# Eight shares of the last expert through six PSUM banks, and a second pair of buffers for its outputs, in a hybrid decoder step on one core

## The chip, the core and the metric

The kernel runs on one core of a Trainium2 chip. The metric is device time in microseconds (us) of one execution. Five engines work side by side and meet by semaphores: TensorE (PE, matrix products into PSUM; PEld is its weight load), VectorE (DVE), ScalarE (ACT), GpSimd (POOL) and SyncE (SP, which issues most DMAs). PSUM is the accumulator memory: 8 banks of 128 x 512 fp32.

## The reference, cut to what matters

Two layers of a decoder run for 256 prompt tokens and 8 x 4 sample tokens, 288 tokens in all, with D_MODEL = 1024, and D_FF = 3584. The second layer ends with a mixture of eight experts, of which each token uses two. After it come a gated residual and a last RMSNorm:

```python
def _moe(h, w_router, b_router, w_gu, w_down):
    ...
    out = jnp.zeros_like(h)
    for e in range(N_EXPERTS):
        out = out + combine[..., e:e + 1] * _swiglu(h, w_gu[e], w_down[e])
    return out

x = x + g2 * f
y = _rmsnorm(x, p['g_norm_final'])
```

## The kernel before, in words

The layers run one after the other. The experts come last but for the residual, the norm, the turning of the result and its stores. Each expert takes 42 weight tiles of 128 x 2048. ACT and DVE split each tile into a high and a low part (`whi`, `wlo`), and PE multiplies high by high, high by low and low by high.

An expert works on 128 slots. `gather` picks the tokens that the router sent to it (a product with the 0/1 matrix `Dm`), `turn_gathered` turns them, and ACT and DVE split them into `XTh` and `XTl`. Tiles 0 to 27 give the gate and up products, tiles 28 to 41 the down product, which fills banks 6 and 7 of `ps` with 128 slots x 1024 outputs, 512 in each bank.

Those outputs go back to the tokens as follows. `y_hi(h)` (ACT, L1012) scales half h (bank 6 + h) by the slots' routing weights and writes its high part to `ysh`. `y_lo(g, h)` (DVE, L1725) writes the rest to `ysl`. `share(g, c)` (PE, L2433 and L2434) multiplies 128 of these outputs, chunk c of 8, with the scatter matrix `DT` and gives 128 x 288, and `add_share(g, c)` (DVE, L1720) adds that to chunk c of `yacc` (which lies on `hT`). Chunks 0 to 3 come from half 0, chunks 4 to 7 from half 1.

For the first seven experts all this is issued between the weight tiles of the next expert, inside a loop that each engine runs eight times. For the last expert it stands behind the loop, alone. There the order on each engine is fixed by the code:

- PE issues `share` for c = 0 to 7. Each one but the first waits for `s_share_added`, since chunks 0 to 3 all go to bank 6 (bank 7 still holds half 1), and chunks 4 to 7 go to banks 6 and 7 in turn.
- ACT runs `y_hi(0)`, waits for `s_share_done` of four shares, and runs `y_hi(1)`, because both halves use the one buffer `ysh`.
- DVE runs `y_lo(…, 0)`, four additions, `y_lo(…, 1)`, four additions.

Then DVE and PE wait until the eighth chunk is added, and each engine meets a branch (DVE L1783, PE L2513, ACT L1057): code for a second round of experts follows, which is jumped over when no expert has more than 128 tokens, as here. Behind the jump DVE adds the gated residual (L1178, L1181, L1183), ACT squares it (L804), PE sums the squares with a matrix of ones (L1808, the norm), DVE scales by the reciprocal (L1790, L1793), PE turns the result (L2396), ACT and DVE copy it out of PSUM (L1067, L1800), and SP stores it (L700).

Of the kernel before, what the change touches and what calls it, by code (L numbers as in the profile page):

```python
# [16 lines left out]
F32 = mybir.dt.float32  # L17
# [3 lines left out]
ALU = mybir.AluOpType  # L21
ACT = mybir.ActivationFunctionType
# [6 lines left out]
NTOK = SEQ + NB * NT  # L29
HD = 64  # L30
FF = 3584
NE = 8
# [54 lines left out]
def trunk(nc, A, O):  # L87
    with ExitStack() as ctx:
# [6 lines left out]
        ps = ctx.enter_context(nc.psum_tensor("ps", [128, 8, 512], F32))  # L95
# [15 lines left out]
        ysh = moe_sb("ysh", [128, 512])  # L111
        ysl = moe_sb("ysl", [128, 512])
        Dm = moe_sb("Dm", [128, 3, 128])
        DT = moe_sb("DT", [128, NTOK])
# [196 lines left out]
        peb = small[:, 44:46]  # L311
        warm = small[:, 60:61]
        ROW_ORDER = (0, 2, 4, 1, 3, 5)
        mx4, sm4 = smp[:, 296:300], smp[:, 300:304]

        s_slot = [sem(f"s_slot{i}") for i in range(RING)]
# [442 lines left out]
        def _(a):  # L759
# [251 lines left out]
            def y_hi(h):  # L1011
                a.activation(ysh[:], ps[:, 6 + h, :], ACT.Identity, scale=slotw).then_inc(s_y_hi, 1)  # L1012

            def experts(rnd):
                B = (NE + 1) * rnd
                a.wait_ge(s_round_clear, rnd + 1)
                gathered(B)
                gathered_hi(B)
                with a.Fori(0, NE) as e0:
                    e = e0 + NE * rnd  # L1020
                    for i in range(TILES_E):
                        wait_expert_tile(a, e, i)
                        for p in range(2):
                            c0 = HALF * p
                            a.wait_ge(s_tile_done, e * (2 * TILES_E) + (2 * (SPLIT_AT_M + i - SPLIT) + p + 1))
                            a.activation(whi[:, i % SPLIT, c0:c0 + HALF], ring[:, (T_MOE + i) % RING, c0:c0 + HALF], ACT.Copy  # L1026
                                         ).then_inc(s_split_hi, 1)
                        if i == 2:
                            a.wait_ge(s_tile_done, e * (2 * TILES_E) + 2 * SPLIT_AT_M)
                            y_hi(0)  # L1030
                        if i == 10:
                            a.wait_ge(s_share_done, (e0 + B) * 8 + 4)
                            y_hi(1)
                        if i == 36:
                            gathered(e0 + (B + 1))
                        if i == 38:
                            gathered_hi(e0 + (B + 1))
                        if i % 4 == 2 and 6 <= i <= 30:
                            j = (i - 6) // 4
                            a.wait_ge(s_tile_done, e * (2 * TILES_E) + 2 * (SPLIT_AT_M + 4 * j + 4))  # L1040
                            if j:
                                a.wait_ge(s_eact_ready, e * 7 + j)
                            a.activation(siluM[:], ps[:, 2 * (j % 2), :], ACT.Silu).then_inc(s_silu_ready, 1)
                        if i % 4 == 2 and 10 <= i <= 34:
                            j = (i - 10) // 4
                            a.wait_ge(s_eact_turned, e * 7 + (j + 1))
                            a.activation(actTh[:, 4 * j:4 * j + 4, :], ps[:, 4 + j % 2, :].rearrange("p (k s) -> p k s", k=4),
                                         ACT.Copy).then_inc(s_eactT_hi, 1)
                a.wait_ge(s_tile_done, (NE * rnd + NE) * (2 * TILES_E) + 2 * SPLIT_AT_M)
                y_hi(0)  # L1050
                a.wait_ge(s_share_done, (B + NE) * 8 + 4)
                y_hi(1)

            a.wait_ge(s_count_ready, 1)
            c = a.value_load(cnti[0:1, 0:1], min_val=0, max_val=NTOK)
# [15 lines left out]
        def _(v):  # L1071
# [646 lines left out]
            def add_share(g, c):  # L1718
                v.wait_ge(s_share_done, g * 8 + (c + 1))
                v.tensor_tensor(yacc[:, c, :], yacc[:, c, :], ps[:, 6 if c < 4 else 6 + c % 2, 0:NTOK], ALU.add  # L1720
                                ).then_inc(s_share_added, 1)

            def y_lo(g, h):
                v.wait_ge(s_y_hi, g * 2 + (h + 1))
                v.scalar_tensor_tensor(out=ysl[:], in0=ps[:, 6 + h, :], scalar=slotw, in1=ysh[:].bitcast(F32),  # L1725
                                       op0=ALU.mult, op1=ALU.subtract).then_inc(s_y_lo, 1)

            def experts(rnd):
                L = 2 if rnd else 1
                B = (NE + 1) * rnd  # L1730
                base = {0: 0, 1: 9, 2: 27}[rnd]
                if rnd:
                    v.wait_ge(s_gather_ready, 9 * rnd)
                    v.wait_ge(s_share_added, 8 * B)
                    v.memset(ps[:, 6:8, :], 0.0)
                    v.memset(slotw, 0.0)
                    v.memset(DT[:].bitcast(F32), 0.0).then_inc(s_round_clear, 1)
                    matrices(rnd, 0, base, B)
                gathered_lo(B)
                with v.Fori(0, NE) as e0:  # L1740
                    e = e0 + NE * rnd
                    for i in range(TILES_E):
                        for p in range(2):
                            c0 = HALF * p
                            v.wait_ge(s_split_hi, e * (2 * TILES_E) + (2 * (SPLIT_AT_M + i) + p + 1))
                            v.tensor_tensor(wlo[:, i % SPLIT, c0:c0 + HALF], ring[:, (T_MOE + i) % RING, c0:c0 + HALF],  # L1746
                                            whi[:, i % SPLIT, c0:c0 + HALF].bitcast(F32), ALU.subtract).then_inc(s_lo_ready, 1)
                        if i == 2:
                            y_lo(e0 + B, 0)
                        if 7 <= i <= 10:  # L1750
                            add_share(e0 + B, i - 7)
                        if i == 10:
                            y_lo(e0 + B, 1)
                        if 13 <= i <= 16:
                            add_share(e0 + B, i - 9)
                        if i == 19:
                            v.wait_ge(s_weights_turned, e + 1)
                            v.tensor_scalar(DT[:], ps[:, 7, 0:NTOK], 0.0, None, ALU.is_gt)
                            v.tensor_reduce(slotw, ps[:, 7, 0:NTOK], AX, ALU.add).then_inc(s_scatter_ready, 1)
                            matrices(rnd, e0 + 1, e0 * L + (base + L), e0 + (B + 1))  # L1760
                        if i == 38:
                            gathered_lo(e0 + (B + 1))
                        if i % 4 == 2 and 6 <= i <= 30:
                            j = (i - 6) // 4
                            v.wait_ge(s_silu_ready, e * 7 + (j + 1))
                            if j >= 2:
                                v.wait_ge(s_eact_turned, e * 7 + (j - 1))
                            v.tensor_tensor(actM[:, j % 2, :], siluM[:], ps[:, 2 * (j % 2) + 1, :], ALU.mult
                                            ).then_inc(s_eact_ready, 1)
                        if i % 4 == 2 and 10 <= i <= 34:  # L1770
                            j = (i - 10) // 4
                            v.wait_ge(s_eactT_hi, e * 7 + (j + 1))
                            v.tensor_tensor(actTl[:, 4 * j:4 * j + 4, :], ps[:, 4 + j % 2, :].rearrange("p (k s) -> p k s", k=4),
                                            actTh[:, 4 * j:4 * j + 4, :].bitcast(F32), ALU.subtract).then_inc(s_eactT_lo, 1)
                y_lo(B + NE, 0)
                for c in range(DC):
                    if c == 4:
                        y_lo(B + NE, 1)
                    add_share(B + NE, c)
                v.wait_ge(s_share_added, 8 * (B + NE + 1))  # L1780

            experts(0)
# [21 lines left out]
        def _(pe):  # L1804
# [622 lines left out]
            def share(g, c):  # L2427
                if c % 4 == 0:
                    pe.wait_ge(s_y_lo, g * 2 + (c // 4 + 1))
                if c:  # L2430
                    pe.wait_ge(s_share_added, g * 8 + (c if c < 5 else c - 1))
                out = ps[:, 6 if c < 4 else 6 + c % 2, 0:NTOK]
                pe.matmul(out, ysh[:, 128 * (c % 4):128 * (c % 4) + 128], DT[:], start=True, stop=False)  # L2433
                pe.matmul(out, ysl[:, 128 * (c % 4):128 * (c % 4) + 128], DT[:], start=False, stop=True).then_inc(s_share_done, 1)  # L2434

            def experts(rnd):
# [68 lines left out]
                                                    start=first and k == 0, stop=last and k == 27)  # L2505
                            ins.then_inc(s_tile_done, 1)
                for c in range(DC):
                    share(B + NE, c)
                pe.wait_ge(s_share_added, 8 * (B + NE + 1))

            c_ = pe.value_load(cnti[0:1, 0:1], min_val=0, max_val=NTOK)
# [91 lines left out]
```

## Time and profile before

| | us |
|---|---|
| median of the 3 runs before | 1997.77 |
| lowest and highest of them | 1997.26, 2001.41 |
| the profiled execution's own time | 2004.52 |
| its span, from the first to the last instruction | 2002.8 |
| busy in the span: PE, DVE, ACT | 1876.5, 1407.4, 1103.2 |

The profile is of one execution, so its durations are to be set against its own 2004.52 us. The span is from the first instruction to the last; the rest lies around it. PE is busy 94% of the span, with a mean granted clock of 0.958 of full speed. "Idle before" in a row is the time for which the engine stood before the instruction, with what ended it. A start time in a row is counted from the span's start.

### The profile page before, as it was taken

The numbers are of one execution on the slowest core, as the hardware profiler recorded it, in microseconds if no ns is written. First come the engines' busy times: TensorE is split into PE (matmuls) and PEld (weight loads), VectorE is DVE, ScalarE is ACT, GpSimd is POOL, SyncE is SP. The second block draws the span as 40 slices with busy tenths as digits, with TensorE's granted clock in tenths as the row PEclk, the third lists the DMA queues.
The fourth block names the chain that finished last, engine by engine and source line by source line (L and its number), as shares of the span: only waits on it lengthen the run. The fifth ranks groups of instructions, "written<-read, shape, count | busy, mean of one in ns | idle before, by whom it ended". The sixth has DMA issues, their size and how long they took to land.

```text
span 2002.8 us, 33164 instructions
## 1 busy us (share of the span) xinstructions
PE 1876.5 (94%) x11935; PEld 1546.5 (77%) x11935; DVE 1407.4 (70%) x1944; ACT 1103.2 (55%) x1319; POOL 51.6 (3%) x95
## 2 busy tenths in 40 slices
PE   4889999869899999898999999999999999999996
PEld 3556666557899999897788888888888888888884
DVE  2433358552534434566998989989899898998985
ACT  2332225421332233433687778877788777887773
POOL 2100020020000000000000000000000000000000
PEclk9889979998999999998899999999999999999997
DMA  9666630186789874351799999999999999999990
GB/s 275 225 233 215 205 126 12 40 278 182 279 316 336 302 256 164 123 168 66 257 350 354 343 355 358 351 352 342 355 356 351 348 348 354 357 351 350 348 335 25
DMA packets 236650, 537.74 MB, mean 268 GB/s; under 512 B 13916, under 2 KB 34756, under 8 KB 236422
## 3 DMA queue, kind: packets, MB, share of 16 engines
q1 hardware_dynamic: 230114, 511.18, 71.9%
q0 software_dynamic: 5744, 24.85, 3.7%
q8 instruction: 66, 1.08, 0.2%
q10 hardware_dynamic: 692, 0.35, 0.1%
q14 instruction: 34, 0.28, 0.0%
HBM read 533.31 MB, written 11.35 MB: 272 GB/s over the span
## 4 chain that ended last, share of the span: by engine, by line
PE 87%; DVE 5%; SPq 2%; DMA 2%; issue 1%; ACT 1%; ACTq 0%; DVEq 0%; PEldq 0%
PE ps L2504 15%; PE ps L2468 10%; PE ps L2470 10%; PE ps L2469 10%; PE ps L1808 7%; PE ps L2274 6%; PE ps L2276 6%; PE ps L2275 6%; DMA ring<-in_w_ada 2%; PE ps L2416 2%; PE ps L1914 2%; PE ps L2003 2%; PE ps L2005 1%; PE ps L2004 1%; PE ps L2452 1%
## 5 line engine op out<-in xcount | busy, mean ns | idle before, releaser
L1746 DVE TENSOR_TENSOR wlo<-ring,whi 128x1024 fp32r<-128x1024 f32 x672 | 800.0, 1221 | 77.9 <-ACT whi L1026 46.5
L1026 ACT ACTIVATE whi<-ring 128x1024 fp32r<-128x1024 f32 x672 | 711.1, 1062 | 218.3 <-PE ps L2470 130.8
L2468 PE MATMUL ps<-whi,XTh 128*128 128x512 f32 x896 | 355.3, 397 | 3.0 <-DVE wlo L1746 3.0
L2470 PE MATMUL ps<-whi,XTl 128*128 128x512 f32 x896 | 350.7, 391 | 0.0
L2469 PE MATMUL ps<-wlo,XTh 128*128 128x512 f32 x896 | 350.3, 391 | 0.0
L1528 DVE TENSOR_TENSOR flo<-ring,fhi 128x2048 fp32r<-128x2048 f32 x42 | 96.2, 2292 | 164.6 <-ACT fhi L787 164.6
L2470 PEld LDWEIGHTS ps<-whi,XTl 128*128 128x128 f32 x896 | 168.8, 188 | 36.6
L2468 PEld LDWEIGHTS ps<-whi,XTh 128*128 128x128 f32 x896 | 168.8, 188 | 36.1 <-issue 3.4
L2469 PEld LDWEIGHTS ps<-wlo,XTh 128*128 128x128 f32 x896 | 169.0, 189 | 32.2
L787 ACT ACTIVATE fhi<-ring 128x2048 fp32r<-128x2048 f32 x42 | 80.3, 1914 | 155.3 <-PE ps L2276 155.2
L2504 PE MATMUL ps<-whi,actTh 128*128 128x512 f32 x448 | 141.3, 396 | 0.0
L2274 PE MATMUL ps<-hTh,fhi 128*128 128x288 f32 x448 | 134.9, 301 | 5.8 <-DVE hTl L1155 5.8
L2504 PE MATMUL ps<-wlo,actTh 128*128 128x512 f32 x448 | 138.4, 390 | 0.0
L2504 PE MATMUL ps<-whi,actTl 128*128 128x512 f32 x448 | 138.1, 390 | 0.0
L2276 PE MATMUL ps<-hTh,flo 128*128 128x288 f32 x448 | 132.8, 296 | 0.0
L2275 PE MATMUL ps<-hTl,fhi 128*128 128x288 f32 x448 | 132.8, 296 | 0.0
L2504 PEld LDWEIGHTS ps<-wlo,actTh 128*128 128x128 f32 x448 | 84.1, 188 | 18.0
L2504 PEld LDWEIGHTS ps<-whi,actTl 128*128 128x128 f32 x448 | 84.1, 188 | 17.9
L2504 PEld LDWEIGHTS ps<-whi,actTh 128*128 128x128 f32 x448 | 81.7, 188 | 18.0 <-issue 2.9
L2274 PEld LDWEIGHTS ps<-hTh,fhi 128*128 128x128 f32 x448 | 84.9, 190 | 9.0 <-issue 9.0
L2275 PEld LDWEIGHTS ps<-hTl,fhi 128*128 128x128 f32 x448 | 84.9, 190 | 0.0
L2276 PEld LDWEIGHTS ps<-hTh,flo 128*128 128x128 f32 x448 | 84.9, 189 | 0.0
(386 smaller groups left out, 2808.1 us busy)
## 6 DMA issues: line engine op xcount, KB each, us to landing
ring<-in_w_moe_gu SPq DMA_DIRECT2D x224, 1024.0 KB, 7.0
ring<-in_w_moe_down SPq DMA_DIRECT2D x112, 1024.0 KB, 7.2
ring<-in_w_ada SPq DMA_DIRECT2D x48, 1024.0 KB, 6.3
ring<-in_w_ff_gu SPq DMA_DIRECT2D x28, 1024.0 KB, 7.5
ring<-in_w_ff_down SPq DMA_DIRECT2D x14, 1024.0 KB, 5.3
ring<-in_cache_sel_kv SPq DMA_DIRECT2D x96, 128.0 KB, 2.4
ring<-in_w_conv_in SPq DMA_DIRECT2D x12, 1024.0 KB, 5.0
ring<-in_w_nsa_in SPq DMA_DIRECT2D x10, 1024.0 KB, 7.0
```

What stands on the lines that cost most here:

```text
L787: a.activation(fhi[:, i % SPLIT_F, :], ring[:, ffn_at[i] % RING, :], ACT.Copy).then_inc(s_split_hi, 2)
L1026: a.activation(whi[:, i % SPLIT, c0:c0 + HALF], ring[:, (T_MOE + i) % RING, c0:c0 + HALF], ACT.Copy).then_inc(s_split_hi, 1)
L1528: v.tensor_tensor(flo[:, i % SPLIT_F, :], ring[:, ffn_at[i] % RING, :], fhi[:, i % SPLIT_F, :].bitcast(F32), ALU.subtract).then_inc(s_lo_r ...
L1746: v.tensor_tensor(wlo[:, i % SPLIT, c0:c0 + HALF], ring[:, (T_MOE + i) % RING, c0:c0 + HALF], whi[:, i % SPLIT, c0:c0 + HALF].bitcast(F32) ...
L1808: return pe.matmul(out, l, r, start=(k == 0), stop=(k == n - 1), **kw)
L2274: pe.matmul(out, hi, xh, start=first, stop=False)
L2275: pe.matmul(out, hi, xl, start=False, stop=False)
L2276: return pe.matmul(out, lo, xh, start=False, stop=last)
L2468: pe.matmul(out, XTh[:, kc, :], hi, start=kc == 0, stop=False)
L2469: pe.matmul(out, XTh[:, kc, :], lo, start=False, stop=False)
L2470: ins = pe.matmul(out, XTl[:, kc, :], hi, start=False, stop=kc == 7)
L2504: ins = pe.matmul(ps[:, 6 + h, :], a_[:, k, :], w_[:, kk, 512 * h:512 * h + 512], start=first and k == 0, stop=last and k == 27)
```

## The change

The last expert's tail is written apart from the other seven's. Half 1 gets buffers of its own for its high and low parts: the first 512 columns of `XTh` and `XTl`, which hold gathered tokens that nobody reads at that point (the gather for a ninth expert). ACT takes half 1 right behind half 0. DVE takes both low parts and then makes the eight additions. PE writes chunks 0 to 7 to banks 2, 3, 4, 5, 6, 7, 2, 3. Chunks 6 and 7 wait until chunks 0 and 1 have been added. Both ACT and DVE wait for `s_xt_lo`, which says that the last gather's low parts are written.

```diff
+        SHARE_BANK = (2, 3, 4, 5, 6, 7, 2, 3)
+        ylast = [(ysh[:], ysl[:])] + [tuple(x[:, 0:4, :].rearrange("p c s -> p (c s)") for x in (XTh, XTl))]
...
                 y_hi(0)
-                a.wait_ge(s_share_done, (B + NE) * 8 + 4)
-                y_hi(1)
+                a.wait_ge(s_xt_lo, 2 * (B + NE + 1))
+                a.activation(ylast[1][0], ps[:, 7, :], ACT.Identity, scale=slotw).then_inc(s_y_hi, 1)
...
                 y_lo(B + NE, 0)
+                v.wait_ge(s_xt_lo, 2 * (B + NE + 1))
+                v.wait_ge(s_y_hi, (B + NE) * 2 + 2)
+                v.scalar_tensor_tensor(out=ylast[1][1], in0=ps[:, 7, :], scalar=slotw, in1=ylast[1][0].bitcast(F32),
+                                       op0=ALU.mult, op1=ALU.subtract).then_inc(s_y_lo, 1)
                 for c in range(DC):
-                    if c == 4:
-                        y_lo(B + NE, 1)
-                    add_share(B + NE, c)
+                    v.wait_ge(s_share_done, (B + NE) * 8 + (c + 1))
+                    v.tensor_tensor(yacc[:, c, :], yacc[:, c, :], ps[:, SHARE_BANK[c], 0:NTOK], ALU.add).then_inc(s_share_added, 1)
...
                 for c in range(DC):
-                    share(B + NE, c)
+                    if c % 4 == 0:
+                        pe.wait_ge(s_y_lo, (B + NE) * 2 + (c // 4 + 1))
+                    if c >= 6:
+                        pe.wait_ge(s_share_added, (B + NE) * 8 + c - 5)
+                    yh, yl = ylast[c // 4]
+                    out = ps[:, SHARE_BANK[c], 0:NTOK]
+                    pe.matmul(out, yh[:, 128 * (c % 4):128 * (c % 4) + 128], DT[:], start=True, stop=False)
+                    pe.matmul(out, yl[:, 128 * (c % 4):128 * (c % 4) + 128], DT[:], start=False, stop=True).then_inc(s_share_done, 1)
```

On DVE, from the end of the experts' loop (`ysl` is the low part) to the branch around the second round, before:

```order
L1740 COMPARE_AND_BRANCH
L1725 SCALAR_TENSOR_TENSOR ysl<-ps,route,ysh 128x512 [waits s_y_hi]
L1720 TENSOR_TENSOR hT<-hT,ps 128x288 [waits s_share_done] x4
L1725 SCALAR_TENSOR_TENSOR ysl<-ps,route,ysh 128x512 [waits s_y_hi]
L1720 TENSOR_TENSOR hT<-hT,ps 128x288 [waits s_share_done] x4
L1783 COMPARE_AND_BRANCH [waits s_share_added]
```

and in the changed kernel, on the same engine in the same place:

```order
L1742 COMPARE_AND_BRANCH
L1727 SCALAR_TENSOR_TENSOR ysl<-ps,route,ysh 128x512 [waits s_y_hi]
L1780 SCALAR_TENSOR_TENSOR XTl<-ps,route,XTh 128x512 [waits s_y_hi,s_xt_lo]
L1784 TENSOR_TENSOR hT<-hT,ps 128x288 [waits s_share_done] x8
L1788 COMPARE_AND_BRANCH [waits s_share_added]
```

The second low part moved ahead of all eight additions, which now stand in one row; no instruction was added or dropped.

On PE, the shares of chunks 2 to 7 behind the loop (`DT` is the scatter matrix), before:

```order
L2433 MATMUL ps<-DT,ysh 128x288 [waits s_share_added]
L2434 MATMUL ps<-DT,ysl 128x288
L2433 MATMUL ps<-DT,ysh 128x288 [waits s_share_added]
L2434 MATMUL ps<-DT,ysl 128x288
L2433 MATMUL ps<-DT,ysh 128x288 [waits s_share_added,s_y_lo]
L2434 MATMUL ps<-DT,ysl 128x288
L2433 MATMUL ps<-DT,ysh 128x288 [waits s_share_added]
L2434 MATMUL ps<-DT,ysl 128x288
L2433 MATMUL ps<-DT,ysh 128x288 [waits s_share_added]
L2434 MATMUL ps<-DT,ysl 128x288
L2433 MATMUL ps<-DT,ysh 128x288 [waits s_share_added]
L2434 MATMUL ps<-DT,ysl 128x288
```

and the same six chunks in the changed kernel:

```order
L2519 MATMUL ps<-DT,ysh 128x288
L2520 MATMUL ps<-DT,ysl 128x288
L2519 MATMUL ps<-DT,ysh 128x288
L2520 MATMUL ps<-DT,ysl 128x288
L2519 MATMUL ps<-DT,XTh 128x288 [waits s_y_lo]
L2520 MATMUL ps<-DT,XTl 128x288
L2519 MATMUL ps<-DT,XTh 128x288
L2520 MATMUL ps<-DT,XTl 128x288
L2519 MATMUL ps<-DT,XTh 128x288 [waits s_share_added]
L2520 MATMUL ps<-DT,XTl 128x288
L2519 MATMUL ps<-DT,XTh 128x288 [waits s_share_added]
L2520 MATMUL ps<-DT,XTl 128x288
```

The matmuls are the same in number and shape; of the seven waits for an addition only the last two are left, and they are for additions six places back.

## Rows read from the trace of the kernel before

**Rows 1.** The page's chain that ended last, by engine and by line.

```profile
PE 87%; DVE 5%; SPq 2%; DMA 2%; issue 1%; ACT 1%; ACTq 0%; DVEq 0%; PEldq 0%
PE ps L2504 15%; PE ps L2468 10%; PE ps L2470 10%; PE ps L2469 10%; PE ps L1808 7%; PE ps L2274 6%; PE ps L2276 6%; PE ps L2275 6%; DMA ring<-in_w_ada 2%; PE ps L2416 2%; PE ps L1914 2%; PE ps L2003 2%; PE ps L2005 1%; PE ps L2004 1%; PE ps L2452 1%
```

**Rows 2.** The chain in order of time, 1940 to 2003: start, us, what.

```profile
1949.94 19.07 PE ps L2504 x84
...
1969.04 0.69 ACT ysh L1012
...
1969.76 0.76 DVE ysl L1725
...
1970.57 0.40 PE ps L2433
...
1971.14 0.47 DVE hT L1720
...
1971.65 0.40 PE ps L2433
...
1972.72 0.61 PE ps L2433
...
1974.12 0.61 PE ps L2433
...
1975.00 0.70 ACT ysh L1012
...
1975.72 0.76 DVE ysl L1725
...
1976.53 0.61 PE ps L2433
...
1979.29 0.47 DVE hT L1720
...
1979.78 0.06 DVEq L1783
1979.85 2.96 issue
...
1984.56 6.58 PE ps L1808 x16
```

**Rows 3.** The timeline, 1960 to 2003: start, us, instruction [idle before].

```profile
1977.41 0.93 DVE L1720 TENSOR_TENSOR hT<-hT,ps 128x288 f32<-128x288 f32 x2 [0.94 <-PE ps L2434]
...
1978.57 0.44 PE L2433 MATMUL ps<-DT,ysh 128*128 128x288 f32 x1
...
1978.81 0.44 PE L2434 MATMUL ps<-DT,ysl 128*128 128x288 f32 x1
```

**Rows 4.** The line of the low parts, all 18: ns min/median/max.

```profile
L1725 DVE SCALAR_TENSOR_TENSOR ysl<-ps,route,ysh x18: 744/745/752, 969.5 to 1975.7; 128x512 fp32r<-128x512 f32 x18
```

**Rows 5.** The timeline of PE, 1858 to 1868, a share inside the loop.

```profile
1863.37 0.29 PE L2433 MATMUL ps<-DT,ysh 128*128 128x288 f32 x1
1863.50 0.29 PE L2434 MATMUL ps<-DT,ysl 128*128 128x288 f32 x1
```

**Rows 6.** PE by stretches: length, busy (instructions), granted clock, DMA share, GB/s.

```profile
1970.50:1972.40 1.90, 1.06 (x4) 1.00 0.00 0
1972.70:1975.00 2.30, 1.69 (x4) 0.50 0.00 0
...
1984.50:1989.50 5.00, 4.94 (x11) 0.50 0.00 0
1989.50:1991.20 1.70, 1.63 (x7) 0.99 0.00 0
...
1996.40:1999.70 3.30, 3.30 (x18) 0.50 0.51 184
```

**Rows 7.** DMA queues from 1979.5 to 1983: packets, MB, share.

```profile
q8 instruction: 1, 0.02, 1.7%
q14 instruction: 1, 0.01, 0.9%
```

## The prediction

> **What bounds the kernel now.** I read the page's chain first, and the reader is to see there that PE's matmuls make up 87% of what the end hangs on, most of it in the dense and expert products [rows 1]. The diff touches none of those; it touches only what stands behind the experts' loop. So the second view is the chain in order of time over the last 60 us, and the question is how much of it lies between the last expert matmul and the branch behind the shares. The last products of L2504 end at 1949.94 + 19.07 = 1969.01 [rows 2]. The branch L1783 starts at 1979.78 [rows 2]. Between the two, from ACT's start at 1969.04 to 1979.78, the chain goes from ACT to DVE to PE to DVE, eight times over, and never has two engines busy for long: 10.74 us in which every step waits for the one before. That is the stretch to work on; nothing in it waits for a DMA.
>
> The third view is the timeline, for what these steps cost where they follow each other without a wait, and the fourth is the granted clock by stretches, because PE leaves full clock inside this tail: 1.00 (2.4 GHz) up to 1972.4, then 0.50 (1.2 GHz) [rows 6], after PE had been busy 1.06 us of 1.90 there.
>
> **The change part by part.** The change removes work from no engine. It takes waits away, so the sum is made as a new chain from 1969.04, in the profiled execution.
>
> 1. ACT's first half: 0.69 us from 1969.04; DVE's first low part from 1969.76 for 0.76, to 1970.52 [rows 2]. Both unchanged.
> 2. ACT's second half. Before, it waits for share 3 and runs 1975.00 to 1975.70 [rows 2]. Now it stands right behind the first. Its wait for `s_xt_lo` is over long before, since the gather it speaks of came with tile 38 of the loop. It runs from about 1969.75 to 1970.45, beside DVE's 1969.76 to 1970.52, so it costs nothing. If that cover went (if ACT and DVE could not read two banks of PSUM together), it would cost at most its own 0.70; behind it on ACT is only a branch, and ACT has nothing on the chain until the squares of the residual.
> 3. DVE's second low part moves ahead of the additions: 0.745 us [rows 4]. The 18 of this line lie within 744 to 752 ns, so buffer and bank do not matter. It runs 1970.54 to 1971.29. Share 0 on PE (0.40 from 1970.57, second matmul, first addition able to start at 1971.14 [rows 2]) lies beside it. So the first addition is 1971.31 instead of 1971.14: +0.17 us on the path. Queued behind the low part are all eight additions, and the branch behind them.
> 4. Eight additions in a row. Two that follow each other took 0.93, that is 0.467 each [rows 3]. Eight: 3.74 us, 1971.31 to 1975.05, if PE keeps ahead.
> 5. PE ahead of DVE? At full clock the two matmuls of a share start 0.13 apart [rows 5], so a share takes 0.26 against an addition's 0.467. At half clock they start 0.24 apart [rows 3], so 0.48 a share. In the first case PE is never waited for; chunks 6 and 7 wait for additions 0 and 1 (1971.78, 1972.25), and are done before 1973, where DVE wants them at 1974.1 and 1974.6. In the second the eighth share would be done at 1970.57 + 0.85 + 7 x 0.48 = 1974.8, and the last addition would end at 1975.3. I take the first, since the rows give full clock up to 1972.4 [rows 6]; the other end is +0.25.
> 6. The extra waits on DVE and ACT are for semaphores long since set. The nearest rows are the 0.02 to 0.05 us holes between linked rows of the chain; 0 to 0.1 us, I take 0.
>
> New end of the last addition: 1975.05 instead of 1979.76 (1979.29 + 0.47 [rows 2]): 4.71 us earlier in that execution.
>
> What follows moves along with it. DVE and PE both wait at the branch for the eighth addition. The 2.96 us that DVE then stands, and which the chain calls issue, come behind DVE's own branch at 1979.78 [rows 2]; in that stretch one packet each goes over the two instruction queues [rows 7], so I read it as code that is fetched once the jump is taken, and it moves with the jump. If it were bound to a fixed moment instead, the sum would be near zero: the second rival below. By the Trainium skill (Runtime: NRT & Kernel Launch, "Instruction fetch mechanics") a taken branch to code that is not loaded holds the engine until that code is fetched; by that rule the wait begins at the branch and shifts whole.
>
> The one term that does not carry over to the timed runs is the clock. In the profiled execution PE fell to half clock at chunk 2. A share with its addition took 1971.65 - 1970.57 = 1.08 at full clock, and 1974.12 - 1972.72 = 1.40 at half [rows 2, 6]. This fall came right at the start of the thin stretch; where it comes later, chunks 2 and 3 cost the old kernel 2 x 0.32 = 0.64 less, and it loses less by its waits. So the gain has the ends 4.1 and 4.7 from this alone. With +0.25 of step 5 and 0.1 of step 6 the bounds are 3.75 and 4.75. I take 4.4, a middle between the row's 4.7 and the 4.1, as the fall may lie anywhere in that stretch.
>
> Set against the medians: the profiled execution took 2004.52, of which 2002.8 are the span; that would become 2000.1. It is 6.75 us above the median of the timed runs, 1997.77, and 3 us above their highest. No view shows the tails of the timed runs. Their instructions are the same, and but for the clock's fall I have no reason for other differences there, so I take the difference over: 1997.77 - 4.4 = 1993.4 us.
>
> **Rivals.**
>
> The clock takes part of it back. PE is now idle from about 1973 until the norm, some 7 us where it had 1979.3 to 1984.56 before. The norm's 16 matmuls took 6.58 [rows 2]: 11 of them in 5.00 us at half clock, the rest in 1.6 at full [rows 6]. All at half clock they would take 16 x 0.45 = 7.2, 0.65 more; the turning at the end was mostly at half clock already (18 in 3.30 us [rows 6]) and has little to lose. With the mid gain of 4.4 that leaves 3.75: 1994.0 us. For it: the fall has to be made good anew after each idle stretch, as the trace shows at 1989.5. Against: the clock was at half when the norm began in the old kernel too, so the start is the same and only the moment of recovery differs, which may as well come sooner (5.3 us for the norm at 0.33 each, a gain of 1.3).
> The Trainium skill says that a kernel which cycles through PSUM banks can leave the PE idle often enough between groups that its clock swings and throughput falls (TensorE: Matmul & The Clock Gate, "A second HAM failure mode: psum-queue depth-cycling"). The trace has the clock swing already with one bank.
> With the shares at half clock as well, step 5's second case, the gain is 4.4 - 0.65 - 0.25 = 3.5, and the time 1994.3 us; I count that in with this rival.
>
> The code fetch is a fixed moment, not the jump's. Then DVE stands 7 us instead of 3 and the gain is nearly eaten; what is left is at most what PE and ACT need less, 0 to 1 us: 1997.2 us. For it: DVE, PE and ACT each jump here, and ACT's jump now comes 5.2 us sooner. Against: one packet on each instruction queue right behind the two jumps [rows 7].
>
> Slower: a second fetch in series. The added waits may shift the code behind them by an instruction or so, and with it the place of the jump's target in the fetched pieces. If the residual on DVE and the norm on PE each ran out of loaded code once more, each would stand about 2.96 us, the one row there is for such a wait [rows 2]: 5.9 - 4.4 = 1.5 us slower, 1999.3. It decides from 4.4 us of added standing, so one such wait is not enough. Against: the old tail runs through without a second hole of that kind.
>
> **How the numbers follow.** The forecast 0.68, the clock 0.20, the fixed fetch 0.07, the second fetch 0.05. A change of less than 0.2%, 4.0 us here, can hardly be told from none. The forecast lies only 0.4 us beyond that bound, with bounds of 3.75 and 4.75 and the spread of medians on top, so I count five parts in six of it as faster (0.57), and a quarter of the clock case (0.05): 0.62 faster. Within 0.2%: 0.11 of the forecast, 0.15 of the clock case, 0.07 of the fixed fetch: 0.33. Slower: 0.05. For the range: three runs of one kernel spread over 4.15 us, so a median can stand about 1.5 us off on either side. Low: 1997.77 - 4.75 - 1.4 = 1991.6. High: the clock case at 1994.0 and 1.5 on it, and some of the way to the fixed fetch at 1997.2: 1996.4.
>
> **What the changed profile would show.** Right: ACT's two instructions follow each other at the tail; DVE's two low parts follow each other, then eight additions about 0.467 apart with no idle time that ends at PE; last addition about 6.0 us behind ACT's first start instead of 10.7; the hole behind DVE's branch again about 3.0 us; everything else of the tail in the same distances, but for the norm's length with the clock. Wrong: idle time before the additions that ends at PE L2520 (step 5); the low part or the second ACT instruction longer than 0.75 and 0.70 (steps 2 and 3); a hole of 7 us or a second one of 3 us behind the branch; or a gain in the tail that the times of whole runs don't show, in which case the moment of the clock's fall in the old kernel has been taken wrongly.

## The result, and the profile after

Thirteen runs of each kernel: 1989.7 us (1985.08 to 1995.21) after, 1997.77 us (1991.08 to 2002.03) before. The ratio is 0.9963 with a 95% interval of 0.9949 to 0.9976, that is 7.4 us less, and 4.8 to 10.2 by the interval. The medians themselves lie 8.1 us apart. The forecast was 1993.4 us, 4.4 less, with a range from 1991.6 to 1996.4. The direction was right; the gain was larger than forecast, and 1989.7 lies below the range.

The profiled execution of the changed kernel took 1985.08 us, its span is 1983.4, against 2004.52 and 2002.8. These 19.4 us must not be read as the change. Its chain, in the part that answers to [rows 2] (start, us, what):

```profile
1936.26 19.07 PE ps L2509 x84
...
1955.35 0.69 ACT ysh L1014
...
1956.07 0.60 DVE ysl L1727
1956.67 0.07 issue
1956.74 0.74 DVE XTl L1780
1957.48 2.98 DVE hT L1784 x8
...
1960.49 0.06 DVEq L1788
1960.55 3.00 issue
...
1965.31 6.03 PE ps L1813 x16
```

The last expert products take 19.07 us in both kernels, but they start at 1936.26 here and at 1949.94 before. So 13.7 of the 19.4 us were there before the changed code was reached. The reader is to set the two chains side by side at a common mark. I take ACT's first start behind the last expert product, 1955.35 here and 1969.04 before:

| us | before | after | less |
|---|---|---|---|
| ACT's first start to the branch | 10.74 | 5.14 | 5.60 |
| the branch to the norm's first matmul | 4.78 | 4.82 | 0 |
| the norm's 16 matmuls | 6.58 | 6.03 | 0.55 |
| from there to the span's end | 11.7 | 12.1 | -0.4 |
| the whole tail | 33.8 | 28.1 | 5.7 |

The 0.4 us that the last part is longer lie behind the last copy out of PSUM, where the stores end: from that copy's start to the span's end it is 2.7 us before (2000.09 to 2002.8) and 3.1 after (1980.29 to 1983.4).

The timeline of the changed kernel shows the new tail (start, us, instruction, idle before):

```profile
1957.11 0.29 PE L2520 MATMUL ps<-DT,ysl 128*128 128x288 f32 x1
...
1957.44 3.01 DVE L1784 TENSOR_TENSOR hT<-hT,ps 128x288 f32<-128x288 f32 x8
...
1963.55 0.29 DVE L1180 TENSOR_TENSOR nT<-hT,modT 128x128 f32<-128x128 f32 x1 [3.10 <-issue]
```

Eight additions in 3.01 us, the last of them 0.449 long, start 2.56 / 7 = 0.37 apart. The list of that line in the changed kernel (ns min/median/max) says how long each lasts:

```profile
L1784 DVE TENSOR_TENSOR hT<-hT,ps x8: 447/449/455, 1957.4 to 1960.0; 128x288 f32<-128x288 f32 x8
```

Each lasts 449 ns, yet eight fit in 3.01 us: they overlap by about 80 ns. The low parts do too: about 745 ns each, but the second starts 0.67 behind the first. PE's row above is share 0, which ends at 1957.40; the first addition starts 0.04 behind it.

By stretches, PE in the changed kernel (length, busy, granted clock, DMA share, GB/s), over the shares, ahead of the norm, and in the two parts of the norm:

```profile
1956.80:1959.20 2.40, 2.32 (x16) 1.00 0.01 3
1962.50:1965.30 2.80, 0.00 (x0) 0.50 0.03 9
1965.30:1968.80 3.50, 3.49 (x7) 0.50 0.00 0
1969.00:1971.30 2.30, 2.30 (x10) 0.97 0.00 0
```

All sixteen matmuls of the shares ran at full clock, in one block of 2.3 us. The clock had gone to half by 1962.5 and the norm began at half, as it did before [rows 6].

### The profile page after: what moved, and what is told of

Same layout as the page of the kernel before. It is cut to its first block, busy times and chain, and to the rows that moved or that the text cites. A ratio compares the mean times of both kernels' runs of the same rounds, so it can differ in the third digit from the quotient of the medians.

```text
span 1983.4 us, 33164 instructions
## 1 busy us (share of the span) xinstructions
PE 1856.5 (94%) x11935; PEld 1536.6 (77%) x11935; DVE 1406.4 (71%) x1944; ACT 1102.7 (56%) x1319; POOL 51.4 (3%) x95
## 4 chain that ended last, share of the span: by engine, by line
PE 87%; DVE 6%; SPq 2%; DMA 2%; issue 1%; ACT 1%; ACTq 0%; PEldq 0%; DVEq 0%
PE ps L2509 16%; PE ps L2473 10%; PE ps L2475 10%; PE ps L2474 10%; PE ps L1813 7%; PE ps L2279 6%; PE ps L2281 6%; PE ps L2280 6%; PE ps L2421 2%; PE ps L2008 2%; PE ps L1919 1%; PE ps L2010 1%; PE ps L2009 1%; PE ps L2457 1%; DMA ring<-in_w_ada 1%
```

## The experiments

Where the tail is compared, it is from ACT's first start behind the last expert product to the span's end, and "the stretch" is from that start to DVE's branch.

**e1, the kernel before again.** No edit.

> The kernel before, unchanged, timed against itself. After the result two theories stand. T1: the change alters only the tail; up to 500 us the two profiled executions differ by chance, by up to 13.7 us, and from there to the last expert matmul they run in step within 0.05 us, so a ratio of whole runs carries noise of the first 500 us. T2: the first 500 us of the changed kernel are really shorter. T1 expects here a ratio near 1 but with an interval about as wide as that of the result (some 0.5%), and a profiled execution whose first 500 us differ from the first one's by several us again, with the tail from the last expert matmul (1969.01) to the span's end 33.8 us within 0.7. T2 expects the first 500 us to repeat within 2 us.

Measured: ratio 0.9998 (0.9982 to 1.0014). Its chain:

```profile
1962.06 0.69 ACT ysh L1012
...
1972.80 0.06 DVEq L1783
1972.87 2.91 issue
...
1977.54 6.69 PE ps L1808 x16
```

The stretch is 10.74 us and the tail 33.8, equal to the first profile to 0.1. The mark itself stands at 1962.06 instead of 1969.04. So 7 us of difference between two executions of one kernel lie ahead of the tail. The clock by stretches (the shares' two halves, as in [rows 6]) gives this:

```profile
1963.50:1965.40 1.90, 1.06 (x4) 1.00 0.00 0
1966.00:1968.00 2.00, 1.44 (x4) 0.50 0.00 0
```

The fall of the clock comes at chunk 2 once more. So it is not chance from one execution to the next, as far as two profiles can say.

**e2 and e9, the changed kernel again, twice.** No edit.

> The changed kernel again, beside e1 on the same chip. T1: the tail from the last expert matmul to the span's end is 28.1 us, 5.7 less than before, within 0.7 for the clock; the first 500 us may be anywhere in the range that e1 and before show; the ratio tends to 0.997 (5.7 of 1998), and may lie 0.1% off that. T2: the ratio is again 0.996 or less, and the first 500 us again some 13 us under before's.

> The changed kernel a third time. T1: the tail from the last expert matmul to the span's end is again 28.2 to 28.5 us against 34.2 to 34.3 before, the first 500 us are where the others lie (PE's 4000th matmul at 541 to 555 us in the ten profiles so far), and the whole runs give a ratio of 0.997, so that the mean of the three is nearer 5.9 us than 7.4. T2: the ratio is 0.996 or less again, and the 4000th matmul at 545 us or earlier a third time.

Measured: 0.9963 (0.9947 to 0.9979) and 0.9976 (0.9964 to 0.9988). The stretch is 5.13 and 5.14 us, the tail 27.9 and 27.8, the norm 6.15 and 6.26. The mark lies at 1958.05 and 1961.12. With the result that makes three comparisons, 7.4, 7.4 and 4.8 us less; weighted by their intervals, 6.3 with about 1.6 on either side. The tail's 5.9 (33.8 less 27.9) is inside, and the third comparison lies on its other side. That agrees with T1; T2 had expected 0.996 or less a third time, and PE's 4000th matmul at 545 us or earlier, which came at 547.3.

The expectations of e6, e9 and e10 count the tail from the start of the last expert product, some 0.4 us ahead of the mark used here; their 28.2 to 28.5 us are 27.8 to 28.1 by this mark.

Where the rest of the time wanders, the windows from 0 to 500 us show, first of the profile before, then of the changed kernel, then of e1 (PE busy and its instructions, granted clock, DMA share, GB/s):

```profile
0.00:500.00 500.00, 417.05 (x3457) 0.89 0.56 179
```

```profile
0.00:500.00 500.00, 408.03 (x3494) 0.92 0.58 186
```

```profile
0.00:500.00 500.00, 408.28 (x3459) 0.92 0.58 184
```

The first product of the dense layer stands at 507.2 us in the profile before and at 493.3 in the changed kernel's, 13.9 apart, and the mark 13.7 apart: between them the two run in step for 1460 us. The first execution had a lower clock ahead of that product, 0.89 against 0.92. That can't be the whole cause of the spread: e1 has 0.92 as well, and its product stands at 500.3, 7.0 behind the changed kernel's. The cause stays open. T2 isn't excluded by these places alone, as e2 and e9 have the product at 496.5 and 498.9, still ahead of e1's. Against it stands e6 below, which holds the change and has it at 506.4. Over the twelve profiles the mark went from 1955.35 to 1969.04.

**e3, the buffers alone.** The changed kernel with the banks and the waits of before:

```diff
-        SHARE_BANK = (2, 3, 4, 5, 6, 7, 2, 3)
+        SHARE_BANK = (6, 6, 6, 6, 6, 7, 6, 7)
...
-                    if c >= 6:
-                        pe.wait_ge(s_share_added, (B + NE) * 8 + c - 5)
+                    if c:
+                        pe.wait_ge(s_share_added, (B + NE) * 8 + (c if c < 5 else c - 1))
```

> Own buffers for half 1, ACT and DVE take both halves at once, as in the changed kernel, but the shares go to banks 6, 6, 6, 6, 6, 7, 6, 7 with the waits of before. If the buffers alone bring only what ACT's and DVE's second steps cost in the middle (0.70 + 0.76 + about 0.04), the stretch from ACT's first start to the branch is 10.74 - 1.5 + 0.1 = about 9.3 us (up to 0.6 less where the clock falls later). If the buffers were the main part of the gain, it would be under 7.5.

Measured: 9.77 us of stretch, 0.97 less than before, where about 1.4 was expected. Its chain:

```profile
1965.55 0.60 DVE ysl L1727
...
1966.21 0.74 DVE XTl L1780
1966.96 0.43 DVE hT L1784
...
1967.43 0.40 PE ps L2519
...
1970.49 0.25 PE ps L2520
...
1970.77 0.47 DVE hT L1784
1971.23 0.14 issue
1971.37 0.58 PE ps L2519
```

DVE's second low part now stands ahead of the first addition, but it delays nothing: share 1 starts 2.60 us behind ACT's first start (1967.43 - 1964.83), as in the kernel before (1971.65 - 1969.04 = 2.61 [rows 2]). The miss lies at share 4. In the kernel before, 1.55 us pass from the end of share 3 (1974.98) to the start of share 4 (1976.53), for ACT's and DVE's second steps. Here share 4 still has to wait until chunk 3 has been added, because both go to bank 6: from 1970.74 to 1971.37 are 0.63 us. So the buffers bring 1.55 - 0.63 = 0.92. The expectation had taken ACT's and DVE's steps off whole; the addition of chunk 3, which had lain beside them, came onto the chain.

**e5, the banks alone.** The kernel before, its shares written as in the changed one but with `ysh` and `ysl` for both halves:

```diff
-                    share(B + NE, c)
+                    if c % 4 == 0:
+                        pe.wait_ge(s_y_lo, (B + NE) * 2 + (c // 4 + 1))
+                    if c >= 6:
+                        pe.wait_ge(s_share_added, (B + NE) * 8 + c - 5)
+                    yh, yl = ysh, ysl
+                    out = ps[:, SHARE_BANK[c], 0:NTOK]
...
```

> The six banks alone: one pair of buffers for both halves, so ACT still waits for share 3 and DVE's second low part stands between the fourth and the fifth addition. From the rows of e1 and of the changed kernel: first addition 2.09 us after ACT's start, four additions 0.373 apart end at 3.65, the second low part ends at 4.4, share 4 and its addition start at 5.0, four additions end at 6.5. So the stretch from ACT's start to the branch is about 6.5 us of 10.74: if buffers alone give 0.97 (e3: 9.77), and both together 5.6, the banks alone give 4.2 if the two parts nearly add up. If it comes out near 9, the gain needs both parts together.

Measured: 7.23 us, 3.51 less than before, where 4.2 was expected. Its timeline on DVE:

```profile
1964.68 1.55 DVE L1781 TENSOR_TENSOR hT<-hT,ps 128x288 f32<-128x288 f32 x4 [0.63 <-PE ps L2517]
1966.19 0.75 DVE L1726 SCALAR_TENSOR_TENSOR ysl<-ps,route,ysh 128x512 fp32r<-128x512 f32 x1
1967.88 1.90 DVE L1781 TENSOR_TENSOR hT<-hT,ps 128x288 f32<-128x288 f32 x4 [0.94 <-PE ps L2517]
```

The first four additions take 1.55 us, the second four 1.90. Between them the clock fell, and the chain there goes through PE: `1968.33 0.24 PE ps L2516` and its like, 0.48 a share. So at half clock PE is the limit. The first addition starts 2.09 us behind ACT's first start (1964.68 - 1962.59), although no second low part stands ahead of it here. In the changed kernel the shares are over before the fall. Buffers and banks alone give 0.97 and 3.51, together 4.48; both at once give 5.60. The missing 1.1 us needs the two together. I read it as one row of eight shares, in which no addition stands between the halves, and which is over ahead of the fall; no run parts the two.

**e4, additions one by one.** The changed kernel, with a wait of each addition for the one ahead:

```diff
                     v.wait_ge(s_share_done, (B + NE) * 8 + (c + 1))
+                    v.wait_ge(s_share_added, (B + NE) * 8 + c)
```

> The changed kernel, but each of the eight additions on DVE also waits until the one before it has counted up. In the changed kernel they start 0.373 apart although each lasts 0.449. Theory A: an addition that waits for nothing starts before the one ahead of it has ended, and 0.467 was the spacing of additions that wait. Then the spacing here goes back to 0.47 to 0.50 and the stretch from ACT's start to the branch from 5.14 to 5.9 or 6.1. Theory B: the short spacing comes from the banks (each addition reads another bank than PE writes, or than the addition ahead read); then it stays at 0.37 and the stretch at 5.1 to 5.2.

Measured: 6.89 us of stretch, from 5.14. Its chain:

```profile
1962.56 0.47 DVE hT L1785
1963.03 0.03 issue
1963.06 0.02 DVEq L1784
1963.08 0.04 issue
1963.12 0.47 DVE hT L1785
...
1964.75 0.42 issue
1965.17 0.47 DVE hT L1785
```

The overlap goes, and the distance from start to start is 0.56, since the wait stands as a step of its own in DVE's sequencer; once 0.42 us pass that no row explains. That shows what a wait costs, but it doesn't tell A from B: an addition that must wait until the one ahead has ended can't overlap it under either theory. What speaks against B is a row of the kernel before that touches no PSUM, the eight scalings of L1793, each 514 ns long in the list of that line (ns min/median/max):

```profile
L1793 DVE SCALAR_TENSOR_TENSOR nT<-xT,rowsT,std x8: 514/514/519, 1993.7 to 1996.7; 128x288 f32<-128x288 f32 x8
```

All eight take 3.52 us, so they start (3.52 - 0.51) / 7 = 0.43 apart, with the same overlap of about 80 ns.

**e6, the branch ahead of the shares.** In all three engines:

```diff
             experts(0)
             with v.If(c_ > SLOTS_E):
+                last_shares(0)
                 experts(1)
+                last_shares(1)
...
+            with v.If(c_ <= SLOTS_E):
+                last_shares(0)
```

> The changed kernel with the branch around the second round ahead of the last shares instead of behind them (the shares' code stands once inside the branch for the second round and once behind it). DVE, ACT and PE jump while they wait, or while PE still has queued matmuls. If the 2.8 to 3.0 us behind DVE's branch are the fetch of the code that it jumps to, the residual starts within 0.2 us of the last addition, and the tail from the last expert matmul to the span's end is 28.3 - 2.9 = 25.4 us, up to 1 less or more for the clock of the norm. If the hole is something else that the end of the shares sets off (a drain, or a store of DVE's), it stays. If PE's own fetch comes out into the open, share 0 starts late by up to 2 us. Whole runs: ratio to before 0.9955 from the tail alone.

Measured: tail 25.1 us, 2.8 less than the changed kernel's 27.9; whole runs 0.9956 (0.9941 to 0.9971), that is 8.8 us less than before, where the tail has 8.7. On DVE:

```profile
1970.12 3.01 DVE L1795 TENSOR_TENSOR hT<-hT,ps 128x288 f32<-128x288 f32 x8
1973.36 0.29 DVE L1188 TENSOR_TENSOR nT<-hT,modT 128x128 f32<-128x128 f32 x1 [0.24 <-DVE hT L1795]
```

The hole of 3 us behind the additions has shrunk to 0.24, and the shares start no later (the stretch is 5.14). So the hole belonged to the jump. The Trainium skill (Runtime: NRT & Kernel Launch, "Instruction fetch mechanics") says that a taken branch to code which isn't loaded waits for its fetch; by that rule a jump that is taken while the engine stands anyway costs nothing, and this trace agrees.

**e8 and e7, ten added matmuls on PE,** in the changed kernel (e8) and in e6 (e7): six behind the last share (`WARM[0]`, shown here), four ahead of the norm, into bank 1, which nobody reads.

```diff
+                for _ in range(WARM[0]):
+                    pe.matmul(ps[:, 1, :], whi[:, 0, 0:128], whi[:, 0, 0:512], start=True, stop=True)
                 pe.wait_ge(s_share_added, 8 * (B + NE + 1))
```

> The changed kernel with the same ten added matmuls, the branch where it was. Between the branch and the norm PE has no code for a while, so it shows when PE gets it: the four matmuls ahead of the norm start at that moment. If they start more than 0.9 us before the first square is ready (4.2 us behind the last addition), PE's fetch is hidden by DVE's residual; if they start at that time or later, PE's fetch is as much a limit as DVE's. Clock: if the six matmuls keep it from falling, norm 4.7 to 5.0 us; since PE still stands some 3 us, I expect the fall all the same and the norm at 5.5 to 6.9.

> e6 with ten matmuls of 512 columns into an unread bank: six behind the last share, four ahead of the norm (added work, its result is dropped). It asks what the half clock of the norm costs. If the clock stays at 1.00 from the shares into the norm, the norm's 16 matmuls take 4.6 to 5.0 us (0.29 to 0.31 each) instead of 5.5 to 6.9, and the tail is 1 to 1.5 us shorter than in e6, if it doesn't, the tail is the same or longer by the four matmuls, up to 0.9 us.

Measured: e8's tail is 27.2 us, 0.7 less than the changed kernel's; e7's is 24.0, 1.1 less than e6's, and its whole runs gave 0.9950 (0.9935 to 0.9965), 10.0 us less than before, where the tail has 9.8. PE in e8:

```profile
1966.52 1.52 PE L2523 MATMUL ps<-whi 128*128 128x512 f32 x6
1971.68 1.20 PE L2533 MATMUL ps<-whi 128*128 128x512 f32 x4 [3.63 <-issue]
```

PE has its code at 1971.68; DVE had its own at 1970.74, and the first square was ready at about 1972.4. PE's fetch was hidden by about 0.7 us, not by a wide margin. The clock did not fall ahead of the norm, which I had not expected for e8; its windows have

```profile
1966.50:1972.70 6.20, 2.56 (x12) 1.00 0.04 8
```

The norm in e7, one row:

```profile
1969.60 4.35 PE L1830 MATMUL ps<-nT,con 128*128 128x288 f32 x16 [0.40 <-ACT nT L807]
```

4.35 us against e6's 5.82; in the kernels without added matmuls it is 5.52 (e3) to 6.89 (e4). Of these 1.5 us the reciprocal starts 1.2 sooner, since with a fast PE the squares and the load of ACT's table become the chain. The turning then loses part of it again, 4.96 us against e6's 4.50, as it runs at a granted clock of 0.56, where e6's turning had 0.62:

```profile
1978.60:1983.60 5.00, 4.93 (x24) 0.56 0.32 118
```

In e8 it is the same: the reciprocal starts 1.2 us sooner than in the changed kernel, and the turning takes 5.31 against 4.52.

**e10, sixteen more,** in e7 between the norm and the turning, into bank 7.

> e7 and sixteen more added matmuls of 512 columns between the norm and the turning of the result, while ACT and DVE form the reciprocal (added work, result dropped). In e7 PE stands 4.8 to 5.1 us there and the 24 turning matmuls take 4.96 us, at half clock for the most part. If the clock stays up, they take about 3.0 us, bounded by DVE's scaling (3.5 us for eight chunks) with the last group behind it, and the tail falls from 24.5 to 23.2. If the clock isn't what bounds the turning, the tail stays at 24.5. If the sixteen run over into the turning, it grows by up to 0.5.

Measured: tail 23.2 us, 0.8 less than e7's, where 1.3 was expected. In its windows the clock is at 1.00 to the end:

```profile
1964.00:1975.50 11.50, 10.00 (x46) 1.00 0.00 0
1975.50:1979.00 3.50, 1.53 (x12) 1.00 0.72 270
```

The turning is now bounded by DVE's eight scaled chunks, 3.53 us on the chain. The last copy out of PSUM starts 1.7 us sooner behind the mark than in e7 (19.45 against 21.15), but the span ends 3.7 us behind it instead of 2.9, so half of the gain is lost in the stores. In whole runs this kernel gave 0.9961 (0.9947 to 0.9975) from only five runs of its own: 7.8 us less than before, though its tail is 10.6 us shorter in the trace, and no better than e7's 0.9950. Two kernels whose tails differ by 0.8 us can't be ranked by runs that wander by 10.

## Why the prediction missed

**What held.** The place and the mechanism: a tail of steps in turn, 10.74 us, nothing in it bound by data. Step 1, to 0.05 us, and step 2: ACT's second half cost nothing beside DVE. Step 5: behind share 0 PE kept ahead at full clock (0.26 a share) and chunks 6 and 7 never waited; and that at half clock PE would be the limit was shown by e5. The hole behind the branch moved with the branch, 3.0 us before and 2.8 to 3.0 after, so the fixed-fetch rival is out, and e6 shows that it belongs to the jump. No second hole came: the slower rival is out. The clock rival has the sign wrong: the norm became 0.3 to 0.7 us shorter in the three profiles, not longer. That is a matter of where the norm falls, not a rule: it took 6.89 in e4 and 6.76 in e5. The forecast had left this term out. The fall can't have been caused by cycling through banks here, as the shares ran at 1.00 in all three.

**Step 4 failed in size.** Eight additions were set at 0.467 each, 3.74 us; they took 3.0. The row that I read [rows 3], two additions in 0.93, was not a pair without a wait. The timeline of the kernel before has these two rows around it, which I should have looked at:

```profile
1977.42 0.44 PE L2434 MATMUL ps<-DT,ysl 128*128 128x288 f32 x1
...
1993.69 3.52 DVE L1793 SCALAR_TENSOR_TENSOR nT<-xT,rowsT,std 128x288 f32<-128x288 f32 x8
```

The sixth share (chunk 5) ended at 1977.42 + 0.44 = 1977.86, just as the first of the two additions did, so PE set the second one's start; the 0.48 between the two is PE's pace at half clock. The changed kernel's row has 0.37 where nothing is awaited, and so have the first four additions of e5 ((1.55 - 0.45) / 3). The trace of before had the right kind of row, only for another line: the scalings of L1793 above, 0.43 apart though 0.51 long.

**Step 3 put 0.17 us on the path that were not there.** It let the first addition follow the second low part, 2.27 us behind ACT's first start. It started 2.09 behind it in the changed kernel, 2.10 in the kernel before and 2.09 in e5, where no second low part stands ahead. The kernel before has these rows:

```profile
1970.81 0.29 PE L2434 MATMUL ps<-DT,ysl 128*128 128x288 f32 x1
1971.14 0.45 DVE L1720 TENSOR_TENSOR hT<-hT,ps 128x288 f32<-128x288 f32 x1 [0.63 <-PE ps L2434]
```

In both kernels share 0 on PE ends last and the addition starts 0.04 behind it. The second low part filled time in which DVE stood anyway, with 0.03 us to spare: it started 0.67 behind the first, not 0.78, and at that pace DVE was free at 1957.41.

Step 3 was too long by 0.18 us and step 4 by 0.73. With them the prediction's 4.71 becomes 5.6, the measured stretch.

**The clock discount was wrong.** I took 0.3 us off because the fall might come later in other executions. In e1 it came at chunk 2 again and the stretch was 10.74 to the hundredth. A fall that I had no second sight of was taken for chance.

**The range was wrong.** With these steps the tail gives 5.7 to 5.9 us, and 1991.9 to 1992.1. The median came out 2.2 to 2.4 us lower still. Three comparisons of the same two kernels gave 7.4, 7.4 and 4.8, so a width of about 3 us on either side belongs to the comparison alone; I had allowed 1.5. It stays open whether the 0.4 us between the tail's 5.9 and the mean of 6.3 are anything; the interval doesn't tell them from nothing.

## What to carry to other kernels

Take the cost of an instruction in a row from the start-to-start distance of a row that demonstrably waits for nothing, and look up for each pair when its inputs landed. A duration or a linked pair is too long by the overlap, here 80 ns of 449. When a step is moved ahead of another one, first see what that other one waits for: the moved step costs only what sticks out of that wait, here nothing. And when a wait is taken off the chain, see which wait ran beside it, as e3 shows: 1.55 us gone, 0.63 in their place. Where whole runs wander by more than the change is worth, compare traces from a common mark on and say how far the runs differ ahead of it. A branch around rare code is cheapest where each engine waits anyway: moving it there brought 2.8 us, half as much as the whole change.

## What the runs showed of the hardware

- VectorE starts an instruction that waits for nothing 75 to 85 ns before the one ahead ends: 449 ns long and 366 apart for 128 x 288 with one operand in PSUM, 745 and 670 for 128 x 512. A wait between them made it 560 apart.
- Two independent engines read different PSUM banks together without a loss: ACT's 0.68 (beside 0.69 alone) and DVE's 0.75 kept their length.
- A taken jump cost DVE 2.8 to 3.0 us and PE about 3.8 until it issued again (e8: from the branch at about 1967.9 to 1971.68), and in e6, where it was taken during a wait, DVE stood 0.24 us behind the additions.
- PE's granted clock fell at the same place of the tail in both profiles of the kernel before, though the moments ahead of it differ by 7 us: about 3.5 us behind ACT's first start. Added matmuls in the idle places kept it at 1.00 up to the norm's end; the norm then took 4.35 us instead of 5.82 (e7 against e6). Where none were added behind the norm, the clock was at half for most of the turning (0.56 in e7).
